# Two-block transformer kernel: compressed attention branch run beside the main attention, and the last two expert pairs added from on-chip results

## The chip, the cores and the metric
The kernel runs on one core of one Trainium2 chip. Its five engines run their own instruction streams: TensorE (PE), VectorE (DVE), ScalarE (ACT), GpSimd (POOL) and SyncE (SP, which here only starts transfers). The metric is the device time of one execution in microseconds; lower is better.

## The reference, cut to what matters
```python
# block 1, on x (512 tokens x 1024)
h = rmsnorm(x, g);  proj = h @ w_in          # q 512, k_c v_c k_s v_s k_w v_w 128 each, gate 24, rwkv, ...
kc = rmsnorm(compress(k_c)); vc = compress(v_c)   # 31 blocks of 32 tokens, stride 16: gelu(flat @ w1) @ w2
o  = g0 * softmax(q kc^T + bias) vc  +  g1 * attend(q, k_s, v_s)  +  g2 * attend(q, k_w, v_w)
x += merge(o, rwkv7(proj)) ;  x += conv_ffn(rmsnorm(x))
# block 2
x += mix(dsa_attention, gla)
h = rmsnorm(x)                                # router: one group of 4, the best 2 of its 8 experts
x += sum over 2 chosen experts e:  weight_e * (silu(h @ Wg[e]) * (h @ Wu[e])) @ Wd[e]   # 32 experts, width 256
```
With 512 tokens the selection of blocks in the second term keeps all blocks, so both attends are causal attention over 512 keys. The compressed branch is the first term of o.

## The kernel before
Everything is float32; a plain float32 matmul shows as two instruction records. Waits between engines are written by hand: `done(...)` names an event, `at(...)` is its semaphore value, and `K.take(ring, key)` hands out the tiles (or the PSUM banks) of a ring in turn and gives the event that freed the last holder. Each engine goes through its own list in order, so an instruction that waits holds up all behind it on that engine.

**Start.** Per block of 128 tokens t, ACT squares the row sums (`norm_square`), DVE scales the rows (`norm_row`), PE transposes them (`norm_turn`, L455) and DVE copies into hT (`norm_out`, L445). Then `nsa_tensor` projects raw 0 and 1 (k_c, v_c), head 0 (k_s), the values vs, then head 1 (k_w), vw and the gate rows, does the first layer of the compression ("hidden", 64 records with 62 columns of weights), and the four q heads (heads 2 to 5). Each head is normed by DVE copy, ACT square, a PE sum (L500), ACT Ln and Exp (L508, L511) and DVE (L517).

**Weights** go through a ring of three 2 MB tiles: kc, kw, w1 of k, w1 of v, q, lora, pairs 0 to 3 of RWKV; each load waits for the holder three before it.

**Compressed branch.** Then, on its own, the compressed attention: keys and values, 64 score records (L846), a softmax per token block (L997, L184, L1003, ACT L916), transposes (L852), 64 value records (L861) and 16 products into obT (L1020). All wait for it (`K.end(M.S)`), and only then does the attention start.

**Attention** has 64 units (branch, token block, head) in 32 steps m of two, and 3 steps more to drain: PE does the scores of step m (L575), the transposes of m-2 (L588) and the values of m-3 (L598); DVE adds the bias, negates and takes the extreme (L172), ACT does the Exp (L624), both copy transposes out. Three banks hold scores, two transposes, two values and one the side job. Pair (r, 4+r) of heads is used for rows 3 and 0, then for 2 and 1; four steps of fill belong to a side job: `side.fill(2)` at every step advances it by two yields on PE, ACT and DVE alike. The side job is the RWKV projections 0 to 10 (`rwkv_project_tensor`, L1180: four yields each, of two matmuls), before which PE turns the RWKV vectors, whose 11 small loads ACT starts after the compressed branch.

**Experts** (`moe_*`). Tokens are gathered into pairs of half tiles (64 slots for each of two experts): 16 base pairs and 8 "over" pairs for what exceeds 64 slots, whose loads and stores are skipped on chip if not used. In a loop over n, PE turns pair n (L3128), does down of n-3 (L3170), the hidden turn of n-2 (L3158) and up of n-1 (L3147). `ORDER` is two base pairs, one over pair, and so on. Results go from PSUM to y rows (L3339, L3206) and to DRAM (slot_out). At the end POOL gathers, for each token block and each of the two choices, the rows of slot_out (L212, 8 gathers of 512 KB), DVE adds each with its weight to x (L3368, 8), and SP stores x.

## Time and profile before

| what | value |
|---|---|
| median of 3 runs | 1808.05 us (1802.29 to 1808.42) |
| the profiled execution's own time | 1801.76 us |
| span of the profile, first to last instruction | 1800.0 us |
| PE / DVE / ACT / POOL busy | 1667.8 / 747.1 / 544.8 / 81.1 us |
| mean granted TensorE clock | 0.959 |
| share of PE in the chain of work that ended last | 88% |

All times in the rows are microseconds from the start of the span. "Granted clock" 1.00 is 2.4 GHz and 0.50 is 1.2 GHz. In a timeline row, "x16" is 16 instructions merged from the first's start to the last's end; the bracket gives the idle time of the engine before them and who ended it.

### The profile page before, as it was taken

Reading aid. Unit: us, or ns where it says so; the run is one execution under the profiler, and the core shown is the slowest. Engines: PE = TensorE matmul, PEld = TensorE weight load, DVE = VectorE, ACT = ScalarE, POOL = GpSimd, SP = SyncE. Lnnn points to the kernel's source line nnn. Section 1 sums busy time; section 2 is a strip of 40 time slices with the busy share of each in tenths; the row PEclk is TensorE's granted clock in tenths of the full one; section 3 lists DMA queues with packets and bytes.
Section 4 is the critical chain, followed back from the end, with each engine's and each line's share of the span. In section 5 each row is a group of like instructions: output and inputs, shape, how many; then the busy total and the mean of one; then the engine's idle time right before and its main releaser. Section 6 shows DMA issues by size and latency. Waiting matters only on the chain.

```text
span 1800.0 us, 24978 instructions
## 1 busy us (share of the span) xinstructions
PE 1667.8 (93%) x10385; PEld 1069.6 (59%) x10385; DVE 747.1 (42%) x1470; ACT 544.8 (30%) x959; POOL 81.1 (5%) x98
## 2 busy tenths in 40 slices
PE   6987999888999999999999999899999969999994
PEld 3645555557976677788888888344654753333331
DVE  2125334565353234554554552385434552122213
ACT  1242233532232123443442431450442411111110
POOL 0000000000000000010010100000000021000001
PEclk9996999998999999999999999999999979999997
DMA  5730130010021524224123141201021458999984
GB/s 168 201 96 13 36 129 1 1 48 3 4 96 47 187 69 132 94 94 138 50 93 129 36 135 52 95 8 47 1 97 45 155 206 308 390 399 381 388 333 164
DMA packets 124856, 228.12 MB, mean 127 GB/s; under 512 B 25196, under 2 KB 75894, under 8 KB 120648
## 3 DMA queue, kind: packets, MB, share of 16 engines
q1 hardware_dynamic: 113596, 202.19, 31.9%
q0 software_dynamic: 5728, 12.63, 2.1%
q10 hardware_dynamic: 5420, 11.71, 1.7%
q8 instruction: 82, 1.34, 0.3%
q14 instruction: 30, 0.25, 0.0%
HBM read 267.36 MB, written 21.01 MB: 160 GB/s over the span
## 4 chain that ended last, share of the span: by engine, by line
PE 88%; DVE 4%; ACT 4%; DMA 2%; issue 1%; POOL 0%; ACTq 0%; POOLq 0%; SPq 0%; DVEq 0%
PE bank L379 19%; PE bank L384 10%; PE bank L386 10%; PE bank L385 10%; PE bank L3147 9%; PE bank L1180 6%; PE bank L3170 5%; PE bank L598 3%; PE bank L1359 2%; PE bank L575 2%; PE bank L588 2%; PE bank L2633 1%; PE bank L3128 1%; PE bank L1404 1%; PE bank L1302 1%
## 5 line engine op out<-in xcount | busy, mean ns | idle before, releaser
L379 PE MATMUL bank<-hT,w 128*128 128x512 f32 (+4 forms) x640 | 204.3, 477 | 8.5 <-DVE dsa_tmp L487 7.5
L384 PE MATMUL bank<-h_hi,cut 128*128 128x512 f32 x464 | 184.4, 397 | 2.4 <-DVE h_lo L442 2.4
L385 PE MATMUL bank<-h_lo,cut 128*128 128x512 f32 x464 | 181.5, 391 | 0.0
L386 PE MATMUL bank<-h_hi,cut 128*128 128x512 f32 x464 | 181.3, 391 | 0.0
L379 PEld LDWEIGHTS bank<-hT,w 128*128 128x128 f32 (+3 forms) x640 | 98.8, 180 | 107.3 <-issue 96.8
L1799 DVE TENSOR_TENSOR cut<-w,cut 128x1024 fp32r<-128x1024 f32 x94 | 110.6, 1222 | 30.6 <-ACT cut L1792 30.6
L1792 ACT ACTIVATE cut<-w 128x1024 fp32r<-128x1024 f32 x94 | 94.0, 1047 | 68.5 <-PE bank L386 65.0
L1180 PE MATMUL bank<-hT,w 128*128 128x512 f32 x224 | 106.0, 612 | 7.2 <-ACT x_res L1195 6.9
L384 PEld LDWEIGHTS bank<-h_hi,cut 128*128 128x128 f32 x464 | 87.7, 189 | 22.2 <-DVE h_lo L442 2.7
L385 PEld LDWEIGHTS bank<-h_lo,cut 128*128 128x128 f32 x464 | 87.7, 189 | 19.8 <-issue 1.7
L386 PEld LDWEIGHTS bank<-h_hi,cut 128*128 128x128 f32 x464 | 87.7, 189 | 18.4
L2219 DVE SCALAR_TENSOR_TENSOR ffn_c<-ffn_u,conv_cols,ffn_c 128x512 f32<-128x512 f32 x88 | 66.1, 751 | 54.2 <-ACT ffn_c L2177 52.7
L3170 PE MATMUL bank<-wd,hT 128*64 128x512 f32 x384 | 87.6, 598 | 0.6 <-DVE hT L3344 0.6
L3147 PE MATMUL bank<-w,hgT 128*64 128x512 f32 x384 | 86.8, 601 | 0.0
L3350 DVE TENSOR_TENSOR hT<-hT,bank 128x256 f32<-128x256 f32 x24 | 10.1, 421 | 169.1 <-ACT hT L3227 169.1
L1180 PEld LDWEIGHTS bank<-hT,w 128*128 128x128 f32 x224 | 40.4, 193 | 53.8 <-issue 38.1
L379 PE MATMUL bank<-w,hT 128*128 128x128 f32 (+1 forms) x256 | 70.7, 434 | 0.9 <-PE bank L674 0.9
L624 ACT ACTIVATE nsa_p<-nsa_s,nsa_stat 128x512 f32<-128x512 f32 (+3 forms) x64 | 35.4, 554 | 113.9 <-DVE nsa_stat L172 102.9
L384 PE MATMUL bank<-cut,ffn_hi 128*128 128x512 f32 x176 | 68.7, 390 | 0.0
L386 PE MATMUL bank<-cut,ffn_lo 128*128 128x512 f32 x176 | 68.5, 389 | 0.0
L385 PE MATMUL bank<-cut,ffn_hi 128*128 128x512 f32 x176 | 68.5, 389 | 0.0
L172 DVE CUSTOM_DVE_ANT_0 nsa_s<-bank,nsa_bias 128x512 f32<-128x512 f32 (+3 forms) x64 | 28.9, 488 | 76.6 <-PE bank L575 76.6
(519 smaller groups left out, 2618.9 us busy)
## 6 DMA issues: line engine op xcount, KB each, us to landing
wd<-in_w_exp_down SPq DMA_DIRECT2D x48, 1024.0 KB
w<-in_w_exp_gate SPq DMA_DIRECT2D x48, 512.0 KB, 9.5
w<-in_w_exp_up SPq DMA_DIRECT2D x48, 512.0 KB, 11.2
w<-in_w_up SPq DMA_DIRECT2D x22, 1024.0 KB, 7.6
w<-in_w_in SPq DMA_DIRECT2D x6, 2048.0 KB, 8.6
slot_out<-n_h ACTq DMA_DIRECT2D x24, 512.0 KB
w<-in_w_in SPq DMA_DIRECT2D x9, 1024.0 KB, 8.6
w<-in_w_out SPq DMA_DIRECT2D x4, 2048.0 KB, 7.9
```

Source lines behind the costliest of these rows:

```text
L379: i = pe.matmul(out, lhs(k), rhs(k), start=(k == 0), stop=(k == n - 1))
L384: pe.matmul(out, lhsT[0], rhs[0], start=start, stop=False)
L385: pe.matmul(out, lhsT[0], rhs[1], start=False, stop=False)
L386: return pe.matmul(out, lhsT[1], rhs[0], start=False, stop=stop)
L575: last = pe.matmul(out, B.q(h)[:, i * P:(i + 1) * P], B.k(h)[:, 0:w], start=True, stop=not masked)
L598: last = pe.matmul(b[:, h * DH:(h + 1) * DH], A.pt[n % 4][:, j * P:(j + 1) * P], A.branches[br].v(h, j), start=(j == 0), stop=(j == i))
L1180: i = pe.matmul(b[:, :], v[:, k, col:col + P], hT[:, k, :], start=(k == 0), stop=(k == KD - 1))
L1792: act.activation(cut_views(C, key)[0], src, ACT.Copy).then_inc(*K.done(C.S.act, C.name, "cut high", key))
L1799: dve.tensor_tensor(lo, src, hi, ALU.subtract).then_inc(*K.done(C.S.dve, C.name, "cut", key, frees=[weights] if key in C.last else []))
L2219: dve.scalar_tensor_tensor(c[:, :], u[:, tap:tap + S], M.cv[:, tap, col:col + 1], c[:, :], ALU.mult, ALU.add).then_inc(*done(M.S.dve, "ffn ...
L3147: m = pe.matmul(out[own, :, :], t[:, k, own], w[side][:, :, i, :], start=(k == 0), stop=(k == KD - 1), skip_group_check=True)
L3170: i = pe.matmul(b[own, :], ht[:, k, own], w[side][:, k, half * 512:(half + 1) * 512], start=(k == 0), stop=(k == 1), skip_group_check=True)
```

## The change
1. The first norm keeps the rows as they are: PE multiplies each 128x128 piece of x with a diagonal of the row scales (`first_norm_turn`), and DVE multiplies the bank with the gain, held as columns, while copying to hT. The vs projection of block t is done between the norm's turns; its weight columns, and the identity, are loaded ahead of the rest. The activation table of Sqrt is loaded ahead.
2. The loads of kw and of the first w1 are started before the eight shifting copies of raw; the RWKV rows are loaded at the start. Bias and pe transposes and the windows come earlier in the lists of PE and DVE.
3. "hidden" goes in two interleaved groups, one for k (output partitions 0 to 63) and one for v (64 to 127), 256 columns each.
4. The compressed branch is padded to 32 blocks, done for two token blocks at a time (2 x 16 score matmuls, 2 x 4 transposes, 8 value matmuls), and is a side job of 20 yields ahead of the RWKV projections. The norm of q head 5 (Ln, Exp, product) is in it too. The attention waits for the q heads that it reads and for the skewed bias, no longer for the whole stage.
5. `ORDER` ends with over pair 23, then base pairs 14 and 15. The results of these two aren't stored: they are multiplied by their slot's weight and split into a high and a low float32r part, and PE adds them to the tokens by a 0/1 matrix (`back`) built on DVE (18 operations, one per n) and 2 x 4 transposes: 32 matmuls into all 8 banks. Their rows in slot_out are set to zero early (2 stores of 512 KB by SP). The eight gathers wait for position 21, not 23, and go to the tiles of the over pairs.
6. Of the eight final additions DVE does five; ACT scales and GpSimd adds (2,0), (3,0) and (3,1). Eight additions of half rows from PSUM (`add_late`) are new.

```diff
+        dve.wait_ge(K.at(N.name, "scale", t), K.at("ident"))
+        dve.tensor_scalar(N.diag[t][:, :], K.c("ident"), N.st[:, 4 * t + 3:4 * t + 4], ALU.mult).then_inc(*K.done(N.S.dve, N.name, "row", t))
...
+        dve.tensor_tensor(N.out[:, f, t * P:(t + 1) * P], norm_bank(K, N, t, half), spread(N.gainT[:, f], P), ALU.mult).then_inc(
...
+        pe.wait_ge(K.at(N.name, "row", t), before)
+        for j in range(4):
+            f = half * 4 + j
+            i = pe.matmul(b[:, j * P:(j + 1) * P], K.x[:, t, f * P:(f + 1) * P], N.diag[t][:, :])
...
-    A.bias_ready = lambda: K.end(M.S)
+    A.bias_ready = lambda: K.at("nsa", "bias skewed")
...
-        B.ready = lambda: K.end(M.S)
+        B.ready = lambda h: [K.at("nsa", "normed", 2 + h % NR), K.at("nsa", "vs", "out"), K.at("nsa", "vw", "out")]
...
+    for half in range(2):
+        b, before = K.take(ring, "compressed", "score", half)
+        pe.wait_ge(before, at("compressed", "key", 1))
+        for j in range(2):
+            i = ROW_ORDER[2 * half + j]
+            for r in range(NR):
+                m = pe.matmul(b[:, (j * NR + r) * DH:(j * NR + r + 1) * DH], M.qT[:, r, i * P:(i + 1) * P], C.key[:, :])
+        m.then_inc(*done(C.S.pe, "compressed", "score", half))
...
+        b, before = K.take(ring, "compressed", "turn", half)
+        pe.wait_ge(before, at("compressed", "prob", half))
+        for q in range(4):
+            m = pe.transpose(b[:, q * P:(q + 1) * P], C.p[half][:, q * P:(q + 1) * P], K.c("ident"))
...
+        b, before = K.take(ring, "compressed", "value", i)
+        pe.wait_ge(before, at("compressed", "copied", n // 2), at("compressed", "v", 3))
+        for q in range(2):
+            lo = (n % 2 * 2 + q) * P
+            m = pe.matmul(b[:, q * 256:(q + 1) * 256], C.pT[n // 2][:, lo:lo + P], C.v[:, :])
...
+    head_log_scalar(act, K, M, 5)
+    head_log_scalar(act, K, C, 0, DH)
+    head_exp_scalar(act, K, M, 5)
+    head_exp_scalar(act, K, C, 0, DH)
...
+        act.wait_ge(at("compressed", "less", half))
+        act.activation(C.p[half], C.p[half], ACT.Exp).then_inc(*done(C.S.act, "compressed", "prob", half))
...
+    head_norm_vector(dve, K, M, 5, M.qT[:, 3, :], M.gains[:, 0:1])
...
+    for g in range(NG):
+        rows, cols = slice(g * DH, (g + 1) * DH), slice(g * NB, (g + 1) * NB)
+        dve.scalar_tensor_tensor(C.key[rows, cols], raw[rows, cols], C.gain[rows, :], e[rows, cols], ALU.mult, ALU.mult).then_inc(
...
+            over(0)
...
+        dve.tensor_tensor(s, K.place.get(("compressed", "score", half), K.banks[0])[:, :],
...
+        dve.tensor_reduce(mx, heads(s), ALU.max).then_inc(*done(C.S.dve, "compressed", "max", half))
...
+        dve.tensor_tensor(heads(s), heads(s), spread(mx, NB), ALU.subtract).then_inc(*done(C.S.dve, "compressed", "less", half))
...
+        dve.wait_ge(at("compressed", "value", i), at("compressed", "coef", n // 2))
+        dve.tensor_tensor(M.o[:, i, :].rearrange("p (g r d) -> p r g d", g=NG, r=NR),
...
+    first_norm_turn(pe, K, K.n1, 0)
+    b, before = K.take("banks", "nsa", "vs")
+    for t in range(TT):
+        if t + 1 < TT:
+            first_norm_turn(pe, K, K.n1, t + 1)
+        pe.wait_ge(before, at("weights", "nsa vs"), at("n1", "out", t, 1))
+        i = values(b, v, 3 * P, t)
+    i.then_inc(*done(S_.pe, "nsa", "vs"))
+    pe.wait_ge(at("weights", "nsa kc"))
...
-        pe.wait_ge(at("weights", "nsa w1", j), at("nsa", "window", j, 1))
-        sums(pe, b[0:NB, j * 256:(j + 1) * 256], lambda k: wj[:, :, k], lambda k: v1[:, k, :], CB // 2).then_inc(
...
+    pe.wait_ge(before, at("nsa", "window pad"), [at("weights", "nsa w1", j) for j in range(2)], at("nsa", "window", 1, NG - 1))
+    for k in range(CB // 2):
+        for j in range(2):
+            i = pe.matmul(b[j * DH:(j + 1) * DH, 0:CHID], wj[j][:, :, k], v1[j][:, k, :], start=(k == 0), stop=(k == CB // 2 - 1))
...
-    for i in range(TT):
-        b, before = K.take("banks", "nsa", "cmp turn", i)
-        pe.wait_ge(before, at("nsa", "cmp prob", i))
-        for g in range(NG):
-            m = pe.transpose(b[:, g * P:(g + 1) * P], M.pc[i][:, g * NR:(g + 1) * NR, :].rearrange("p h n -> p (h n)"), K.c("ident"))
...
+    load_first_layer(0)
...
-ORDER = [n for i in range(NPAIR - NBASE) for n in (2 * i, 2 * i + 1, NBASE + i)]
+ORDER = [n for i in range(NPAIR - NBASE - 1) for n in (2 * i, 2 * i + 1, NBASE + i)] + [NPAIR - 1, NBASE - 2, NBASE - 1]
+NLATE = 2
+STORED = NPAIR - NLATE
+LATE_FROM, LATE_STEPS = 4, 9
+LATE_TURN = [LATE_FROM + LATE_STEPS * u + 7 for u in range(NLATE)]
 SIDES = slice(0, HB), slice(HB, P)
+SHARED_ADDS = [(2, 0), (3, 0), (3, 1)]
+OWN_ADDS = [(1, 0), (1, 1), (2, 1)]
...
+    sp.wait_ge(at("moe", "over cleared"))
+    for u in range(NLATE):
+        n = ORDER[STORED + u]
+        sp.dma_start(M.ys[n * P:(n + 1) * P, :], M.clear[u][:, :]).then_inc(*K.landed(M.none_set[u], "moe", "no rows", u))
...
+        for t in range(TT):
+            i = pe.transpose(b[:, t * P:(t + 1) * P], M.late_at[:, 0, t, :], K.c("ident"))
...
+        for t, half, (b, before) in places:
+            pe.wait_ge(before if u == 0 else None, at("moe", "late", "low", u, half))
+            for i in range(2):
+                m = pe.matmul(b[:, :], M.back[:, u, t * P:(t + 1) * P], M.late[u][i][:, half * 512:(half + 1) * 512], start=(u + i == 0),
+                              stop=(u + i == NLATE))
...
+    for t, j in SHARED_ADDS:
+        act.wait_ge(at("moe", "final", t, j))
+        act.activation(M.final[t][j], M.final[t][j], ACT.Copy, scale=M.weight[j][:, t:t + 1]).then_inc(*done(S_.act, "moe", "final scaled", t, j))
...
+    for u in range(NLATE):
+        for side in range(2):
+            dve.tensor_scalar(M.rel[:, u, side, :, :], pos, -1.0, ALU.mult, float(ORDER[STORED + u] * P + side * HB), ALU.add).then_inc(
...
+        dve.tensor_scalar(M.late[u][0][:, 0:512], bank("moe", "down", STORED + u, 0)[:, :], M.w_slot[:, u:u + 1], ALU.mult).then_inc(
...
+        dve.scalar_tensor_tensor(M.late[u][1][:, cols], bank("moe", "down", STORED + u, half)[:, :], M.w_slot[:, u:u + 1], M.late[u][0][:, cols].bitcast(F32),
...
+                i = dve.tensor_tensor(M.late_at[:, j, :, SIDES[side]], spread(K.c("slot_no"), TT, 1), spread(M.rel[:, u, side, j, :], HB), ALU.is_equal)
...
+            i = dve.tensor_tensor(M.late_at[:, j, :, :], M.late_at[:, j, :, :], spread(M.weight[j], P), ALU.mult)
...
+        i = dve.tensor_tensor(M.late_at[:, 0, :, :], M.late_at[:, 0, :, :], M.late_at[:, 1, :, :], ALU.add)
...
+        dve.tensor_scalar(M.back[:, u, :], b[:, :], 0.0, ALU.is_gt).then_inc(*done(S_.dve, "moe", "back", u))
+        yield
+        dve.tensor_reduce(M.w_slot[:, u:u + 1], b[:, :], ALU.add).then_inc(*done(S_.dve, "moe", "slot weight", u, frees=[("moe", "turn back", u)]))
...
+            dve.tensor_tensor(K.x[:, t, cols], K.x[:, t, cols], bank("moe", "late", t, half)[:, :], ALU.add).then_inc(
...
+        if n - LATE_FROM in (0, LATE_STEPS):
+            side.jobs.append(late_weights((n - LATE_FROM) // LATE_STEPS))
+        side.fill(1)
+        if n == NPAIR + 1:
+            add(0, 0)
+            add(0, 1)
+            late_low(0, 1)
+    late_low(1, 1)
+    for t, j in OWN_ADDS:
+        add(t, j)
...
+        add_late(t)
...
+    pool.wait_ge([at("moe", "y stored", n) for n in range(STORED - 2, STORED)], [at("moe", "no rows", u) for u in range(NLATE)], at("moe", "up done", ORDER.index(NPAIR - 1)), at("moe", "places"))
...
-        s, before = K.take("down weights", "final", t)
-        pool.wait_ge([at("moe", "y stored", n) for n in range(NPAIR - 2, NPAIR)], before, at("moe", "places"))
         for j in range(2):
-            pool.gather(s[:, j, :], M.ys[:, :], M.posi[:, j, t:t + 1]).then_inc(
-                *K.landed(M.fin[t], "moe", "final", t, *(("first",) if j == 0 else ())))
...
+            pool.gather(M.final[t][j], M.ys[:, :], M.posi[:, j, t:t + 1]).then_inc(*K.landed(M.fin[t][j], "moe", "final", t, j))
+    for t, j in SHARED_ADDS:
+        pool.wait_ge(at("moe", "final scaled", t, j), at("moe", "x", t, 0) if j else None)
+        pool.tensor_tensor(K.x[:, t, :], K.x[:, t, :], M.final[t][j], ALU.add).then_inc(*done(M.S.pool, "moe", "x", t, j))
...
+    v, w_in = weight_view(t0, 512), rows_of(K.w["w_in"])
+    x_rows(0)
+    sp.dma_start(K.consts[:, 0:P], K.consts_dram[:, 0:P]).then_inc(*K.landed(K.ident_in, "ident"))
+    x_rows(1)
+    sp.dma_start(v[:, :, 3 * P:4 * P], w_in[:, :, COL_VS:COL_VS + P]).then_inc(*K.landed(K.vs_in, "weights", "nsa vs"))
+    x_rows(2)
+    x_rows(3)
+    sp.dma_start(v[:, :, 0:3 * P], w_in[:, :, COL_KC:COL_KC + 3 * P]).then_inc(*K.landed(K.w_in[t0.name], "weights", "nsa kc"))
+    sp.dma_start(K.consts[:, P:], K.consts_dram[:, P:]).then_inc(*K.landed(K.const_in, "consts"))
...
```
(The norm of q head 5 and the RWKV vectors leave their old places with it. `head_log_scalar` and `head_exp_scalar` are the two halves of the old Ln and Exp helper.)

## Rows read from the trace of the kernel before

**Rows 1.** Windows: us, busy us of PE, PEld, DVE, ACT, POOL, granted clock, DMA share, GB/s
```profile
128.00:163.00 35.00, 22.55 (x180) 17.57 (x180) 19.78 (x74) 9.57 (x14) 0.17 (x3) 0.50 0.09 21
163.00:200.00 37.00, 35.22 (x138) 18.00 (x139) 10.53 (x35) 10.55 (x33) 0.00 (x0) 0.93 0.22 57
```

**Rows 2.** Timeline (start us, us, engine, line, what) of PE: hidden, q projections, last sums
```profile
78.59 15.73 PE L379 MATMUL bank<-w,cmp_win 128*62 128x256 f32 x64 [2.01 <-DVE cmp_win L950]
94.25 14.00 PE L379 MATMUL bank<-hT,w 128*128 128x512 f32 x32
...
116.67 7.03 PE L379 MATMUL bank<-hT,w 128*128 128x512 f32 x16
...
129.96 2.02 PE L500 MATMUL bank<-rw_mixed,consts 128*128 128x512 f32 x2
```

**Rows 3.** Timeline of PE, scores of attention steps 0, 8, 10, 24 and 31
```profile
159.16 2.08 PE L575 MATMUL bank<-ksT,qT 64*128 64x512 f32 x4 [0.64 <-PE bank L861]
...
210.16 0.92 PE L575 MATMUL bank<-ksT,qT 64*128 64x384 f32 x4
...
223.09 0.92 PE L575 MATMUL bank<-ksT,qT 64*128 64x384 f32 x4
...
307.46 0.92 PE L575 MATMUL bank<-kwT,qT 64*128 64x384 f32 x4
...
326.19 0.70 PE L575 MATMUL bank<-kwT,qT 64*128 64x256 f32 x4
```

**Rows 4.** Timeline of the end: down of the last pair and what follows
```profile
1770.88 3.65 PE L3170 MATMUL bank<-wd,hT 128*64 128x512 f32 x16 [0.61 <-DVE hT L3344]
...
1774.57 0.60 ACT L3206 ACTIVATE n_h<-bank 128x512 f32<-128x512 f32 x1 [4.09 <-PE bank L3170]
...
1777.34 0.96 POOL L212 DMA_INDIRECT wd<-slot_out,posi  x1 [79.61 <-DMA slot_out<-n_h]
...
1794.23 2.61 DVE L3368 SCALAR_TENSOR_TENSOR x_res<-wd,moe_s,x_res 128x1024 f32<-128x1024 f32 x2 [1.34 <-DMA wd<-slot_out,posi]
```

**Rows 5.** Timeline, work like that which is moved or added
```profile
46.72 5.52 PE L379 MATMUL bank<-w,hT 128*128 128x128 f32 x48
...
132.73 1.28 ACT L511 ACT_TABLE_LOAD   x1
...
163.84 0.72 ACT L624 ACTIVATE nsa_p<-nsa_s,nsa_stat 128x512 f32<-128x512 f32 x1 [10.91 <-issue]
...
313.39 0.69 DVE L746 TENSOR_TENSOR att_o<-bank,coef 128x512 f32<-128x512 f32 x1
```

**Rows 6.** Timeline of PE and SP: norm, first projections, q load
```profile
18.99 1.97 PE L455 MATMUL bank<-consts,n_h 128*128 128x128 f32 x8 [1.04 <-DVE n_h L434]
...
21.95 22.29 PE L379 MATMUL bank<-hT,w 128*128 128x512 f32 x48 [0.99 <-DVE hT L445]
...
52.07 7.03 PE L379 MATMUL bank<-hT,w 128*128 128x512 f32 x16
...
74.11 22.35 SPq L205 DMA_DIRECT2D w<-in_w_in  x12
```

**Rows 7.** Chain that ended last: start us, us, what; attention's end, experts
```profile
334.97 0.70 DVE obT L749
...
1406.24 0.24 PE bank L385
...
1748.49 7.02 PE bank L3147 x32
```

**Rows 8.** Windows, while the q weights are loaded (columns as in the first)
```profile
82.00:84.00 2.00, 2.00 (x8) 1.37 (x7) 0.00 (x0) 0.00 (x0) 1.57 (x3) 0.78 1.37 218
```

**Rows 9.** DMA queues (packets, MB, share): 74 to 88 us, and 1400 to end
```profile
q1 hardware_dynamic: 8320, 2.10, 88.2%
...
q10 hardware_dynamic: 2448, 8.91, 5.5%
```

**Rows 10.** Instruction groups of GpSimd: busy us, mean ns | idle before it
```profile
L2241 POOL TENSOR_TENSOR ffn_c<-ffn_c 128x512 f32<-128x512 f32 x22 | 28.4, 1290 | 305.2 <-ACT ffn_u L2181 305.2
```

More of the change, by code:

```diff
@@ L1024, in nsa_vector @@
-    dve.wait_ge(K.end(M.S))
+    head_raw_vector(dve, K, M.C, 0, DH)
+    dve.wait_ge(at("nsa", "vc"), at("compressed", "v zero"))
+    for j in range(4):
+        at_ = (slice(NB * j, NB * (j + 1)), slice(j * DH, (j + 1) * DH))
+        dve.tensor_copy(M.C.v[at_], bank("nsa", "vc")[at_]).then_inc(
+            *done(S_.dve, "compressed", "v", j, frees=[("nsa", "vc")] if j == 3 else []))
+    rwkv_vectors_vector(dve, K)
+    dve.wait_ge(at("nsa", "bias stored"))
     side = Side()
-    side.jobs.append(rwkv_project_vector(dve, K, range(11)))
+    side.jobs += [compressed_vector(dve, K), rwkv_project_vector(dve, K, range(11))]
@@ L3172, in down, with turn_back @@
             i.then_inc(*done(S_.pe, "moe", "down", s, half, frees=[("weights", "down", s, side) for side in range(2)] if half else []))
+    def turn_back(u):
+        b, before = K.take("banks", "moe", "turn back", u)
+        pe.wait_ge(before, at("moe", "late weights", u))
+        for t in range(TT):
+            i = pe.transpose(b[:, t * P:(t + 1) * P], M.late_at[:, 0, t, :], K.c("ident"))
+        i.then_inc(*done(S_.pe, "moe", "turned back", u))
     for n in range(NPAIR + 3):
@@ L3203, in down @@
     def down(n):
+        if n >= STORED:
+            u = n - STORED
+            act.wait_ge(at("moe", "down", n, 1), at("moe", "slot weight", u), at("moe", "turned", NPAIR - 1, 1))
+            act.activation(M.late[u][0][:, 512:D], bank("moe", "down", n, 1)[:, :], ACT.Copy, scale=M.w_slot[:, u:u + 1]).then_inc(
+                *done(S_.act, "moe", "late", "high", u, 1))
+            return
         yb = M.y[n % 2]
@@ L3216, in over @@
     def over(n):
[L3217 removed]
+        last = [m for m in range(n) if not is_base(m)]
+        act.wait_ge(at("moe", "up done", last[-1]) if last else [at("moe", "h stored", t) for t in range(TT)], at("moe", "tile experts"), at("moe", "over cleared"),
+                    [at("moe", "no rows", u) for u in range(NLATE)])
         experts = [over_expert(act, K, n, side) for side in range(2)]
```

489 lines of the change are left out of this document (292 added, 197 removed).

## The prediction
> **What bounds the kernel now.** I read the chain that ended last first: TensorE is most of it, so a change counts where PE is idle, slow or given less to do. The windows then show where that is. From 128 to 163 us PE is busy 22.55 of 35 us at a granted clock of 0.50, the 1.2 GHz level [rows 1]: that is the compressed branch, alone, a chain of small PE, DVE and ACT operations. The timeline gives its borders: the last q projection ends at 123.7 us [rows 2], the attention's first scores start at 159.16 [rows 3]. The attention is PE-bound: with the side job two steps take 12.93 us (210.16 to 223.09), without it seven take 18.73, 2.68 each [rows 3]. PE sets the pace of the experts too. The tail is not PE's: down of the last pair ends at 1774.5, and the other 25.5 us are a store, eight gathers, the last additions and the store of x [rows 4].
>
> **Start, up to the q projections.** The vs projection (64 records at 5.52/48 = 0.115 us [rows 5], 7.4 us) is done between the turns. The first turn now starts at some 7.4 us, an estimate: before, the last of four rounds of 3.0 us started at 18.99 [rows 6], the first so at 10; a table load of 1.28 us [rows 5] and most of a row scaling are gone, and x comes ahead of the constants. From there PE has 4 x 1.97 + 7.4 = 15.3 us, so raw 0 starts at 22.7, not 21.95, but three projections later (22.1 us) and with the pe transposes (0.3) head 1 starts at 45.1 instead of 52.07 [rows 6]: 7.0 saved. From head 1 to the end of the gate rows it is 22.0 us as before, and 0.9 for the sum of head 0, moved here: 68.0. Bias and gate products take 1.4 us; their waits and the windows are no longer in the way (before, 4.5 us from 74.11 to 78.59), so hidden starts at 69.4. Its 64 records took 15.73 us [rows 2]. In two output halves they should overlap as the experts' do: 32 records of 512 columns on 64 output columns take 7.02 us [rows 7], 0.22 each, where 16 full-width ones take 7.03 [rows 2], 0.44 each. I take 7.5 us, nearest to the experts' form, bounds 7 and 15.7. Hidden ends at 76.9. But the q weights still wait for the gate rows' tile: started at 74.11 [rows 6], 2.10 MB at 218 GB/s [rows 8, 9] is 9.6 us, with 1.3 to start 10.9. Now that is 68.0 + 10.9 = 78.9, and this wait ends last. The q projections start at 79.0 instead of 94.25: **15.2 us saved**. Bounds: hidden without overlap, 85.1, 6 less; the skewed bias (2 MB), now loaded beside the q weights, up to 4 less.
>
> **From the last q projection to the attention.** Before, 123.7 to 159.16: 35.5 us. Now what stays ahead of the first scores is the DVE copy, the square and the PE sum of head 5, which lay around 129.96 [rows 2]: 6.5 us. **29.0 us saved.** ACT's RWKV loads go to the start, where ACT waits for PE anyway (5 us of issues; if they came late, the copy of raw 0 and the windows would, and these have 20 us of room).
>
> **What the attention pays for it.** PE gets 32 score records (0.115 us each: 3.7), 8 transposes (0.13: 1.1) and 16 value records of 256 columns (0.22: 3.5): 8.3 us. Then waits. In step 0 ACT has two table loads (1.28 each), two Ln and two Exp, 4.5 us, behind two Exp of the attention (0.72 each and the read of the sum) [rows 5]. The keys need them, PE's first compressed scores at step 2 need the keys, and behind these on PE is all of step 3. Counted through, PE gets past at 9.0 us after its first scores instead of 4.5. In steps 2 and 3 DVE has bias, max, difference and sum of 512 columns (0.69 each [rows 5]) on top of some 2 us of its own, 4 us against PE's 3.6. I take 4.9 us of waits in all; bounds 0 (all hidden) and 12 (one turn too late at each of ten steps). So steps 0 to 9 take 26.8 + 8.3 + 4.9 = 40 us. Then 22 steps with projections, 11 x 12.93 = 142.2, and 7.0 from step 32 to the last obT [rows 3, 7]. Sum 189.2 against 335.7 - 159.2 = 176.5: **12.7 us lost**. The projections are the same and start ten steps later; 64 of 70 yields are used, so nothing drains behind. Up to the end of the attention: 15.2 + 29.0 - 12.7 = **31.5 us**. Behind it nothing is changed until the experts.
>
> **Experts and tail.** The last over pair is now directly behind another, with one set of weight tiles for both. ACT's queue moved 8.91 MB [rows 9]: 16 stores of 0.52 and one gain of 0.52, so no over pair is loaded with these inputs and it costs nothing. The weights of down 23, now a base pair, are started when down 21 ends, 12 us ahead of use: 2.1 MB at the gathers' rate (4.2 MB in 16.9 us) is 8.4 us, beside the first gathers more: a stall of 0 to 4, taken as 0. The 8 transposes (1.1 us) delay PE. The zero stores (1 MB, 4 us) are hidden behind the routing's DVE chain; uncovered they delay the first token gather by as much. The 18 DVE operations (0.3 to 0.7 us) lie in PE's 7 us of up, where DVE is idle; uncovered 9 us. The gathers start behind down 21 (it ends 12.0 us before down 23 starts, at 1758.9) as they did behind down 23 (1774.5 to 1777.34 [rows 4], 2.8): 1761.7. The last landed 16.9 us after the first was issued; beside the down weights I take 19.5, bounds 16.9 and 25.3: 1781.2. Then ACT scales (1.1), GpSimd adds 1024 columns (2 x 1.29 = 2.6 [rows 10]), DVE adds two halves (1.4), and the store takes 3.2 as before: 1789.5. The other arm: DVE has the high and low parts at 1776.2, PE the 32 products of 0.24 [rows 7] at 1782, DVE three additions (3.9) and eight halves (5.5) at 1785.6, and 3.2: 1788.8. So 1789.5 + 1.1 = 1790.6: **9.4 us saved**.
>
> One price no row has: GpSimd's additions never overlap DVE's in this trace, they alternate [rows 10]. The Trainium skill ("GPSIMD Engine Reference", "Specifications") says that GpSimd's SBUF interface is shared with VectorE and contends with its instructions of two SBUF inputs, as three of the additions here are; no run here shows it, and by it rival 3 would come instead of the forecast.
>
> **Sum.** 1801.76 (the profiled execution's time; its span 1800.0) - 31.5 - 9.4 = 1760.9. The median shown is 6.3 us above that execution, which lies beside the lowest of the three runs; from the median it is 1767.2. I predict 1765.
>
> **Rivals.**
> 1. *The side chain paces the attention.* Each of the first ten steps waits a turn around PE, DVE and ACT, and PE, idle in between, stays at 1.2 GHz. For: one side bank, whose every use waits for another engine; the clock was 0.50 in the old branch [rows 1]. Against: 2.7 us of attention lie between. Price: waits of 12 instead of 4.9, and of 35 us of PE work 10 more: 17, so 1782.
> 2. *The start gains less.* Hidden does not overlap, or the q weights come later: 6, so 1771.
> 3. *GpSimd and DVE take turns at the end.* 3 x 2.6 + 3.9 = 11.7 us from 1776.2, then a pair of halves (1.4), the store (3.2), the transposes (1.1): 1793.6, 3 more, so 1768. For: both read x and gathered rows. Against: the gathers space GpSimd's work out.
> 4. *Slower.* The clock stays at 1.2 GHz through the attention: each us of PE work at full clock costs one more. It decides if that covers over 43 us of the attention's 175, some 13 steps. Against: in 163 to 200 the clock was 0.93 [rows 1], back soon after PE was busy. In full: 1765 + 150 = 1915.
> 5. *More saved.* The side job's waits are hidden: 5, so 1760, and by the profiled execution's level 1756.
>
> **How the numbers follow.** Forecast 0.46, rival 3 0.10, rival 1 0.14, rival 2 0.12, rival 5 0.12, rival 4 0.02, and 0.04 for what lies between 1785 and no gain. Range 1750 to 1782: it holds all but rival 4, the rest and half of rival 1, with the 6 us between levels of runs. Faster by over 0.5% (9 us, what a measurement of this kernel can tell) means under 1799: all but rival 4 and part of the rest, 0.95; same 0.02; slower 0.03.
>
> **What would show it.** In the profile after: head 1's matmuls at 45; hidden 7 to 8 us long from 69; q projections at 79; the first attention scores at 115 and step 10's some 40 us later; the last obT at 304; from the end of the last down to the end of the span some 15 us, not 25.5. I am wrong if hidden takes 15 us, if step 10 comes over 50 us after step 0, if more or less than 1438 us lie between the last obT and the end of the last down, or if the last gather lands over 25 us behind the first issue.

## The result and the profile after

The changed kernel takes 1786.53 us, median of four executions (1784.59 to 1789.02), the kernel before beside it 1807.15 (1802.29 to 1808.42); the ratio is 0.9892, 95% interval 0.9869 to 0.9914. That is faster by 20 us, over the bound of 9 us, and half of the 41 us forecast: 1765 was forecast and the range ended at 1782.

The profiled execution of the changed kernel has a span of 1784.2 us, 15.8 less than that of before. Where these went is seen in TensorE's timeline (start us, us, engine, line, operation), which answers to [rows 2], [rows 3] and [rows 6]:

```profile
23.74 7.03 PE L382 MATMUL bank<-hT,w 128*128 128x512 f32 x16
32.96 14.00 PE L382 MATMUL bank<-hT,w 128*128 128x512 f32 x32 [2.19 <-ACT vs L1076]
47.12 7.13 PE L382 MATMUL bank<-hT,w 128*128 128x512 f32 x16
...
71.54 7.20 PE L1016 MATMUL bank<-w,cmp_win 128*64 128x256 f32 x64
88.47 16.68 PE L382 MATMUL bank<-hT,w 128*128 128x512 f32 x32 [9.72 <-DMA w<-in_w_in]
...
113.78 7.03 PE L382 MATMUL bank<-hT,w 128*128 128x512 f32 x16
...
128.76 2.08 PE L631 MATMUL bank<-ksT,qT 64*128 64x512 f32 x4
```

Hidden (L1016) took 7.20 us instead of 15.73 and started early. But behind it TensorE stood 9.72 us for the q weights, and head 1 starts at 47.12 instead of 45.1. Later in the same timeline, scores of steps 10 and 31, and the last writes of obT:

```profile
169.77 0.92 PE L631 MATMUL bank<-ksT,qT 64*128 64x384 f32 x4
...
313.62 0.70 PE L631 MATMUL bank<-kwT,qT 64*128 64x256 f32 x4
```

```profile
326.05 0.69 DVE L803 TENSOR_TENSOR obT<-obT,att_o 128x512 f32<-128x512 f32 x1
```

The first ten steps take 41.0 us (169.77 - 128.76; 40 forecast). The 21 from there to step 31 take 143.9, or 13.7 for two, instead of 12.93. The page's groups say for what (busy us, mean ns of one | idle us ahead of it, and what ended it):

```profile
L1336 PE MATMUL bank<-hT,w 128*128 128x512 f32 x224 | 103.4, 609 | 14.7 <-ACT x_res L1349 14.7
```

In the kernel before the same group waited 6.9 us for that copy. In the windows (columns as in [rows 1]) the granted clock from 128 to 163 us is 0.71 with 31.67 of 35 us busy, not 0.50 with 22.55 [rows 1]. Within that stretch it is 0.50 up to 137 us and again from 145 to 149 us, and 1.00 from 153 us on:

```profile
128.00:163.00 35.00, 31.67 (x171) 23.46 (x169) 19.11 (x64) 17.85 (x48) 0.17 (x3) 0.71 0.00 1
163.00:200.00 37.00, 34.60 (x173) 20.91 (x173) 17.52 (x50) 11.76 (x37) 0.00 (x0) 1.00 0.13 32
...
145.00:149.00 4.00, 4.00 (x20) 3.88 (x21) 0.33 (x2) 0.00 (x0) 0.00 (x0) 0.50 0.00 0
153.00:157.00 4.00, 4.00 (x32) 2.98 (x30) 1.56 (x9) 2.65 (x9) 0.00 (x0) 1.00 0.00 0
```

The end, timeline of all engines, answers to [rows 4]:

```profile
1762.87 3.65 PE L3332 MATMUL bank<-wd,hT 128*64 128x512 f32 x16 [0.61 <-DVE hT L3593]
...
1766.45 7.70 PE L3359 MATMUL bank<-late,late_back 128*128 128x512 f32 x32
...
1767.98 1.28 DVE L3580 SCALAR_TENSOR_TENSOR x_res<-norm_gain,moe_s,x_res 128x1024 f32<-128x1024 f32 x1
1768.37 9.76 POOL L3652 TENSOR_TENSOR x_res<-x_res,over 128x1024 f32<-128x1024 f32 x3 [4.89 <-ACT over L3428]
1769.36 3.24 DVE L3580 SCALAR_TENSOR_TENSOR x_res<-hT,moe_s,x_res 128x1024 f32<-128x1024 f32 x1
1772.53 3.40 DVE L3580 SCALAR_TENSOR_TENSOR x_res<-over,moe_s,x_res 128x1024 f32<-128x1024 f32 x1
1775.85 4.86 DVE L3588 TENSOR_TENSOR x_res<-x_res,bank 128x512 f32<-128x512 f32 x8
```

Of VectorE's three additions the first takes 1.28 us; the two that lie wholly beside GpSimd's take 3.24 and 3.40. GpSimd's one by one:

```profile
1768.37 3.14 POOL L3652 TENSOR_TENSOR x_res<-x_res,over 128x1024 f32<-128x1024 f32 x1 [4.89 <-ACT over L3428]
1771.48 3.36 POOL L3652 TENSOR_TENSOR x_res<-x_res,over 128x1024 f32<-128x1024 f32 x1
1774.98 3.15 POOL L3652 TENSOR_TENSOR x_res<-x_res,over 128x1024 f32<-128x1024 f32 x1
```

The six end in turn, at 1769.26 (VectorE), 1771.51 (GpSimd), 1772.60, 1774.84, 1775.93 and 1778.13: each of VectorE's 1.09 us after GpSimd's, each of GpSimd's 2.20 to 2.25 after VectorE's, as if only one of the two engines worked at a time. From the end of the last down matmul (1766.5) to the end of the span are 17.7 us, where before they were 25.5.

The account, from the two profiles (us):

| stretch | before | forecast | changed kernel |
|---|---|---|---|
| first scores of the attention | 159.2 | 115.0 | 128.8 |
| from there to the last obT | 176.5 | 189.2 | 198.0 |
| last obT to end of the last down | 1438.9 | 1440 | 1439.8 |
| from there to the end of the span | 25.5 | 15.0 | 17.7 |
| span | 1800.0 | 1759.1 | 1784.2 |

Of the 25.1 us missing, 13.8 are in the first row and 8.8 in the second.

### The profile page after: what moved, and what is told of

The parts are those of the page before. It is cut to its first block, busy times and chain, and to the rows that moved or that the text cites. A ratio compares the mean times of both kernels' runs of the same rounds, so it can differ in the third digit from the quotient of the medians.

```text
span 1784.2 us, 24941 instructions
## 1 busy us (share of the span) xinstructions
PE 1664.2 (93%) x10359; PEld 1069.9 (60%) x10359; DVE 753.6 (42%) x1468; ACT 540.0 (30%) x957; POOL 91.0 (5%) x103
## 4 chain that ended last, share of the span: by engine, by line
PE 87%; ACT 4%; DVE 3%; issue 2%; DMA 2%; ACTq 1%; SPq 0%; DVEq 0%; POOLq 0%
PE bank L382 17%; PE bank L387 10%; PE bank L389 10%; PE bank L388 10%; PE bank L3309 9%; PE bank L1336 6%; PE bank L3332 5%; PE bank L1506 3%; PE bank L654 2%; PE bank L631 2%; PE bank L2780 1%; PE bank L3290 1%; PE bank L1551 1%; PE bank L644 1%; PE bank L1449 1%
## 5 line engine op out<-in xcount | busy, mean ns | idle before, releaser
L1336 PE MATMUL bank<-hT,w 128*128 128x512 f32 x224 | 103.4, 609 | 14.7 <-ACT x_res L1349 14.7
L1336 PEld LDWEIGHTS bank<-hT,w 128*128 128x128 f32 x224 | 41.4, 193 | 59.8 <-issue 43.6
```

Source lines behind the costliest of these rows:

```text
L1336: i = pe.matmul(b[:, :], v[:, k, col:col + P], hT[:, k, :], start=(k == 0), stop=(k == KD - 1))
```

## Experiments

Each was timed beside the kernel before on the same chip. An edit shifts the line numbers behind it by one to six, so the changed kernel's L1336 (the side matmuls) is L1340 or L1341 in some of the rows.

**1 and 2. What holds the q weights up.** The bias load behind them, or the LoRA load behind them:

```diff
+    if H.name == "nsa":
+        pool.wait_ge(K.at("weights", "nsa q"))
     skew = bass.AP(tensor=H.bias_dram.tensor, ...
```
```diff
-    sp.wait_ge(before)                                # LoRA weights
+    sp.wait_ge(before, K.at("weights", "nsa q"))
```

> The changed kernel with one wait more: GpSimd issues the skewed load of the bias table (2 MB, at 76.35 us in the changed kernel) only when the q weights have landed. Theory A (the bias load shares the DMA engines with the twelve 64-column parts and pieces of the q load; in the kernel before it was issued some 82 us, behind the last q part, and each part took 5.0 us, in the changed one the last parts took 9.0 and 11.7 us): every q part lands about 5 us after its issue, the last at 81 to 83 us instead of 88.4, and the first q projection starts there; the engine then pauses about 3 us instead of 9.7, its clock does not fall, and the first 32 records take 14.0 us instead of 16.7. Attention starts 8 to 10 us earlier than 128.8 us, near 119.5, and the time falls by 8 to 10 us, to about 1777 us. Theory B (the LoRA weights that SyncE issues at 78.8 us, or the issue of the parts on SyncE itself, make it late): the q weights still land near 88 us and the time stays within 1 us of 1786.5.

> The changed kernel with one wait more: SyncE issues the LoRA weights (1 MB, at 78.78 us) and all behind them only when the q weights have landed. Theory B (these loads take the bandwidth): the q weights land at 81 to 83 us and the time falls by 8 to 10 us. Theory A (the bias load takes it, and the LoRA load stands behind the q parts in the same queue): the last q part lands at 87 to 88.5 us, attention starts within 1 us of 128.8 us, the time stays within 2 us of 1786.5. If SyncE's own issue were the limit, nothing would change here either, and the run with the late bias would tell.

With the bias load late: 1780.34 us (1779.60 to 1782.80), ratio 0.9860 (0.9831 to 0.9888). Its profile:

```profile
80.77 15.70 PE L382 MATMUL bank<-hT,w 128*128 128x512 f32 x32 [3.40 <-DMA w<-in_w_in]
```

First scores at 120.1, 8.7 us earlier, near the 119.5 of theory A. Of the 8.7 us 1.4 are an earlier start of this execution (hidden starts at 70.17 instead of 71.54), 6.3 the shorter wait, and 1.0 the faster first 32 matmuls. That the clock would not fall was wrong: they took 15.70 us, not 14.0. The time is 6 us below the changed kernel's, where 8 to 10 were expected, and the two intervals (0.9831 to 0.9888, 0.9869 to 0.9914) overlap, so the reading rests on the profile. The LoRA load late: 1784.30 us, ratio 0.9887 (0.9853 to 0.9921), but here theory A failed: the q weights landed at 81.65 in its profile, with the bias load where it was. And its four times fall in two pairs, 1780.4 and 1780.9, 1787.7 and 1788.4. So the landing had two values that neither theory had.

**3. Projections half a step later, as before the change.** A place is one yield of the side work; a step takes two.

```diff
-    side.jobs += [compressed_tensor(pe, K), rwkv_project_tensor(pe, K, range(11))]
+    side.jobs += [compressed_tensor(pe, K), lone_step(), rwkv_project_tensor(pe, K, range(11))]
```
(`lone_step` yields once; the same on ScalarE and VectorE.)

> The changed kernel with one empty place more in the list of side work, between the compressed branch and the projections, on all three engines: the projections come half a step later, as they stood in the kernel before (one place, for the turned vectors, then the projections). Theory P (a projection ends at the end of a step, and ScalarE's copy of the only side bank stands behind the next step's three exponentials and a copy; TensorE waits 1.9 us for it, where it waited 0.7 us): the wait in front of the side matmuls that follow a copy falls from 1.9 to 0.7 us, two steps with a whole projection take 12.9 us instead of 13.4 to 14.1, and attention ends 8 to 12 us earlier counted from its first scores, so the time falls to 1775 to 1779 us. Theory Q (the steps are longer because the compressed branch and its loads share engines and banks with them): two steps still take 13.4 to 14.1 us, and the time stays within 3 us of 1786.5.

1772.43 us (1769.80 to 1775.36), ratio 0.9810 (0.9779 to 0.9841). The group of side matmuls in its page:

```profile
L1340 PE MATMUL bank<-hT,w 128*128 128x512 f32 x224 | 104.1, 603 | 6.9 <-ACT x_res L1353 6.9
```

The waits are 6.9 us again, two steps take 12.93 (seven of the nine pairs from 172 to 288 us), the attention 189.5 us: the 189.2 of the forecast. Theory P held, Q fell. Here too the q weights landed early (81.93), with nothing near them changed; the attention's 8.5 us are the part that this edit explains.

**4. The kernel before, its projections half a step later.** One `yield` more behind the turned vectors.

> The kernel before, with one empty place more behind the turned vectors at the head of its side work, on all three engines, so that the projections end at the ends of steps, as they do in the changed kernel. Nothing else of the change is in it. Theory P (the place of the copy in the step): two steps with a whole projection take 13.4 to 14.1 us instead of 12.9, the 22 steps take 8 to 12 us more, and the time rises to about 1817 us. Theory Q (the compressed branch beside attention is what makes them longer): 12.9 us as before, and the time stays within 2 us of 1807.

The wrong sign: 1797.77 us (1794.84 to 1800.85), ratio 0.9959 (0.9946 to 0.9972), 8 us faster. In its page the side matmuls waited 1.9 us in all:

```profile
L1181 PE MATMUL bank<-hT,w 128*128 128x512 f32 x224 | 103.8, 610 | 1.9 <-ACT x_res L1197 1.9
```

So "a projection must not end with a step" is not the rule. Steps come in pairs, a wide one (two scores of 512 or 384 columns) and a narrow one (128 or 256). In the changed kernel a projection ends with a narrow step, and the next is wide. Its timeline there (ScalarE and TensorE):

```profile
239.48 0.72 ACT L680 ACTIVATE nsa_p<-nsa_s,nsa_stat 128x512 f32<-128x512 f32 x1 [6.01 <-DVE nsa_stat L175]
...
240.20 0.71 ACT L680 ACTIVATE nsa_p<-nsa_s,nsa_stat 128x512 f32<-128x512 f32 x1
...
240.90 0.57 ACT L687 ACTIVATE nsa_t<-bank 128x512 f32<-128x512 f32 x1
241.38 0.58 ACT L1349 ACTIVATE x_res<-bank 128x512 f32<-128x512 f32 x1
...
242.01 3.70 PE L1336 MATMUL bank<-hT,w 128*128 128x512 f32 x8 [1.88 <-ACT x_res L1349]
```

The copy that frees the only side bank stands in ScalarE's queue behind two exponentials and a turned copy of 512 columns, and these wait for the step's scores. In this run a projection ends with a wide step and its copy stands behind narrow operations. That made a theory P2: what stands ahead of the copy in ScalarE's queue sets the wait. Runs 6 and 7 test it.

**5 to 8. The changed kernel again; the copy one place earlier; a whole step later; all additions on VectorE.** The copy one place earlier:

```diff
-        for _ in range(KD // 2):
+        for _ in range(KD // 2 - 1):
             yield
         act.wait_ge(at("rw mixed", q), ...)
         act.activation(K.p1[q % 3][:, 1:S + 1], ...    # the copy, L1349
+        yield
```
A whole step later: `lone_step` of run 3 yields twice. All additions on VectorE:
```diff
-SHARED_ADDS = [(2, 0), (3, 0), (3, 1)]
-OWN_ADDS = [(1, 0), (1, 1), (2, 1)]
+SHARED_ADDS = []
+OWN_ADDS = [(1, 0), (1, 1), (2, 0), (2, 1), (3, 0), (3, 1)]
```

> The changed kernel once more, unchanged. In its first profile the q weights landed at 88.4 us; in the profile of the kernel with the projections half a step later, whose loads stand where they stood, they landed at 81.9 us. Theory C (the landing of this load varies from one execution to the next, with the bias load and the LoRA load behind it): this profile has the last q part anywhere from 81 to 89 us, and where it lands at 82 us attention starts at 120 to 121 us instead of 128.8 and the span is 5 to 8 us shorter. Theory D (it is a matter of the kernel alone): 88 us again, attention at 128.8 us, span within 2 us of 1784. By either the attention stretch stays 198 us long with 14.7 us of waits for ScalarE's copy.

> The changed kernel with ScalarE's copy of a finished projection one place earlier in its side work: in the place in which TensorE issues the last two matmuls of it, thus behind this step's exponentials and ahead of the next step's. Theory P2 (the wait is the exponentials that stand ahead of the copy: three operations on 512 columns give 1.2 to 1.9 us): TensorE no longer waits for it at all, 14.7 us of waits over the ten projections go, attention takes 183 to 184 us instead of 198.0, and the time is 1768 to 1774 us. A rival (ScalarE now blocks ahead of the exponentials until the projection ends, and the turns two steps later come late): waits for the exponentials take the place of the waits for the copy, attention stays above 190 us.

> The changed kernel with two empty places ahead of the projections, a whole step. Theory P as first put (a projection must not end at a step's end) says nothing changes against the changed kernel: waits of 14.7 us, attention 198 us. Theory P2 (the width of the step that follows decides: after an odd step comes one on 512 or 384 columns, whose three operations on ScalarE stand ahead of the copy; after an even one a narrow one on 128 or 256): waits as in the kernel before with one place more, 0.2 to 0.5 us each, 2 to 5 us in all, attention 186 to 189 us, the time 1772 to 1777 us.

> The changed kernel with all eight final additions on VectorE again. Theory E (the three on GpSimd slow the two that VectorE makes beside them from 1.28 us to 3.24 and 3.40 us, so that both orders end at the same time: 1767.98 + 6 x 1.28 = 1775.7 us against 1775.85): the tail behind the last down matmul stays at 17.7 us within 0.6, and the time within 1 us. Theory F, the forecast's (GpSimd takes three additions off VectorE): three more additions of 1.28 us on VectorE, the tail is 3.8 us longer.

The changed kernel again: 1785.35 us (1784.45 to 1788.42), ratio 0.9884 (0.9864 to 0.9905), a wait of 9.35 us for the q weights, first scores at 127.2: the slow landing again, which settled nothing between C and D by itself.

The copy earlier: 1764.80 us (1758.76 to 1769.72), ratio 0.9754 (0.9720 to 0.9788). A whole step later: 1773.61 us (1771.45 to 1779.21), ratio 0.9824 (0.9799 to 0.9850). Their groups, in this order:

```profile
L1336 PE MATMUL bank<-hT,w 128*128 128x512 f32 x224 | 101.2, 598 | 0.0
```
```profile
L1341 PE MATMUL bank<-hT,w 128*128 128x512 f32 x224 | 101.7, 600 | 3.0 <-ACT x_res L1354 3.0
```

No wait, and 3.0 us of waits; the attention takes 179.3 and 186.3 us. P as first put fell, P2 held. The first is 4 us better than P2 said; 2.2 of them are the same 224 matmuls at 101.2 us instead of 103.4. The two times hold more than this edit: in the profile of the whole step the q weights landed early (82.86), in that of the copy late (89.86), and two of the copy's four executions, of which there is no trace, are 10 us shorter than the other two.

All additions on VectorE: 1786.53 us, ratio 0.9887 (0.9868 to 0.9906), and the same tail, 17.6 us:

```profile
1766.98 1.28 DVE L3580 SCALAR_TENSOR_TENSOR x_res<-norm_gain,moe_s,x_res 128x1024 f32<-128x1024 f32 x1
1768.36 1.28 DVE L3580 SCALAR_TENSOR_TENSOR x_res<-hT,moe_s,x_res 128x1024 f32<-128x1024 f32 x1
1769.56 5.25 DVE L3580 SCALAR_TENSOR_TENSOR x_res<-over,moe_s,x_res 128x1024 f32<-128x1024 f32 x4
1774.73 4.87 DVE L3588 TENSOR_TENSOR x_res<-x_res,bank 128x512 f32<-128x512 f32 x8
```

Theory E held, F fell: GpSimd's three additions bring nothing. ScalarE's three scalings are gone here too, but in the changed kernel they ended at 1770.4, ahead of the addition of 3.40 us.

**9. The last q part held until the bias load.** By now the profiles could be sorted by the order of two issues. In the changed kernel's timeline GpSimd issues the bias load, SyncE the eighth and last q part (256 KB):

```profile
76.35 0.96 POOL L208 DMA_DIRECT2D nsa_bias<-nsa_dram  x1 [3.37 <-DMA nsa_dram<-nsa_row]
76.77 1.14 SPq L208 DMA_DIRECT2D w<-in_w_in  x1
```

and its DMA issues say how long that part took (count, KB each, us to landing):

```profile
w<-in_w_in SPq DMA_DIRECT2D x1, 256.0 KB, 11.7
```

In run 3 the part was issued first:

```profile
75.84 1.15 SPq L208 DMA_DIRECT2D w<-in_w_in  x1
76.48 0.96 POOL L208 DMA_DIRECT2D nsa_bias<-nsa_dram  x1 [4.14 <-DMA nsa_dram<-nsa_row]
```
```profile
w<-in_w_in SPq DMA_DIRECT2D x1, 256.0 KB, 6.0
```

```diff
+            if key == ("weights", "nsa q") and n + 1 == len(parts(t)):
+                sp.wait_ge(at("nsa", "bias stored"))
             sp.dma_start(out, src).then_inc(...)
```

> The changed kernel with one wait more: SyncE issues the eighth and last part of the q weights (256 KB) only when the bias row has been stored, which is what GpSimd's 2 MB bias load waits for too, so the two are issued together. In the seven profiles of the changed schedule so far the last part came 0.4 to 0.9 us ahead of the bias load in three, and took 5.9 to 6.1 us, and level with it or up to 0.5 us behind it in four, and took 11.2 to 11.7 us. Theory R (the order of these two issues decides): the last part takes 11 to 12 us in this profile, the q weights land near 87 to 88 us, TensorE waits 9 to 10 us, attention starts at 127 to 129 us, and the times of all executions lie close together near 1786 us. Theory S (the landing varies by itself, whatever the order): an even chance of a last part of 6 us, the q weights at 82 us and times spread from 1779 to 1788 us.

1783.97 us (1782.64 to 1787.60), ratio 0.9882 (0.9861 to 0.9903). Issued at 76.46, 0.08 us behind the bias load (76.38), the part took

```profile
w<-in_w_in SPq DMA_DIRECT2D x1, 256.0 KB, 11.5
```

and TensorE waited 9.53 us. The part was 0.62 us later than in run 3 and landed 6.1 us later (76.46 + 11.5 against 75.84 + 6.0). With this run and the next the nine profiles in which the two issues are close read:

| last q part against the bias load | us to landing |
|---|---|
| 0.69, 0.64, 0.50 us ahead (runs 2, 3, 7) | 6.1, 6.0, 6.0 |
| 0.13 us ahead (run 6) | 11.3 |
| 0.08, 0.41, 0.42, 0.42, 0.43 us behind (runs 9, 10, 5, first profile, 8) | 11.5, 11.1, 11.3, 11.7, 11.2 |

The order sorts all nine: 0.13 us ahead is not enough, 0.50 is. In the kernel before it was 0.90 (80.54 against 81.44), and the part took 5.1.

This is less than theory R asked for. The edit did not move the part: the seventh part went at 75.09 us and the eighth 1.37 us later, as in the changed kernel (75.40 and 76.77) and in run 3 (74.48 and 75.84), so the row had been stored before the queue came to it. Run 9 is a ninth case of the same kernel, and theory S gave its outcome an even chance. Its attention took 194.5 us, not 198.0, and its times spread from 1782.6 to 1787.6, around 1784. So the order goes with the landing time; that it is the cause is not shown. What run 1 shows is that without the bias load beside it the part takes 5.6 us.

The profiles do say what moved. Counted from the first issue of the q load, the eighth part goes after 6.4 to 6.7 us in all of them, but the bias load, which waits for the 20 KB bias row to land in DRAM, after 6.2 to 6.7 in the six slow landings and 7.0 to 7.15 in the three fast. In the kernel before it went after 7.3 us. The row's store itself is issued 2.15 us after the q load's first part in the changed kernel (72.27 against 70.12) and was 3.25 us after it before (77.36 against 74.11): the change brought the bias load closer by making the row earlier.

**10. ScalarE's loads of the RWKV rows late.** `rwkv_rows_scalar(act, K)` moved from ahead of the first copy to behind the tanh.

> The changed kernel with ScalarE issuing the eleven loads of the RWKV rows behind the tanh of the compressed branch (82 us), where it is idle, instead of ahead of its first copy. Theory: its first copy starts at 27.7 us (the end of its other issues) instead of 32.3 us, TensorE's 2.2 us wait for it ahead of the next projections is gone, all up to the gate rows comes 2.1 us earlier, and the time is 1 to 3 us shorter, less than this measurement can hold for certain: the profile decides, by the start of the second projection at 30.8 us instead of 32.96. The rival, the forecast's (ScalarE waits for TensorE anyway): nothing changes.

1782.87 us (1780.22 to 1786.84), ratio 0.9871 (0.9849 to 0.9894). ScalarE's first copy starts at 27.50 instead of 32.31, and the three projections run on without a gap:

```profile
23.58 20.77 PE L382 MATMUL bank<-hT,w 128*128 128x512 f32 x48
...
44.50 7.13 PE L382 MATMUL bank<-hT,w 128*128 128x512 f32 x16
```

Head 1 starts at 44.5 instead of 47.12. The landing of the q weights was the slow one (waited for until 85.29). The interval of the ratio overlaps that of the changed kernel, so here too the profile decides, not the time.

**11. The kernel before with the copy one place earlier.** The edit of run 6, alone.

> The kernel before with the copy one place earlier, and nothing of the change. Theory P2 says that the waits of 6.9 us (ten of 0.69) go, and that attention takes no more than the 170.1 us of the kernel before with one place more (176.5 us in the kernel before), so the time is 6 to 9 us shorter, near 1800 us; the gain of the earlier copy would then be no matter of the change. If it were tied to the compressed branch, the attention stretch would stay at 176.5 us.

A miss: 1804.86 us (1802.11 to 1808.92), ratio 1.0000 (0.9987 to 1.0012), waits of 6.9 us and an attention of 176.6 us as before. There a projection ends in the middle of a step, and on ScalarE nothing stands between its two places in a step, so the earlier place is the same place in the queue. The 0.69 us a piece are the copy itself (0.60) and its signal: they go only if a step's other matmuls lie between the end of a projection and the next one.

**12. Together:** the edits of runs 1, 6, 8 and 10.

> The changed kernel with the bias load behind the q weights, ScalarE's copy one place earlier, the RWKV rows loaded behind the tanh and all eight additions on VectorE. From the runs: first scores at 118 us (128.8 less 8.7 for the q weights and 2.1 for the copy), attention 179.3 us, from its end to the last down matmul 1439 to 1444 us, tail 17.6 us: a span of 1754 to 1759 us, a time of 1755 to 1761 us. A rival (what is saved early is partly given back in the middle, as in the two runs whose middle took 1443 to 1445 us): up to 1765 us.

1760.04 us (1758.17 to 1761.68), ratio 0.9742 (0.9725 to 0.9759): 26 us less than the changed kernel, and the lowest median of all. Its profile has first scores at 119.4, an attention of 182.0, a middle of 1439.3 and a tail of 17.6 us. First scores and attention are 1.4 and 2.7 us over what was expected, both by TensorE's clock: the first 32 q matmuls took 17.07 us where run 1 took 15.70, and the first ten steps 43.8 us at a mean granted clock of 0.69 where run 6 took 41.0 at 0.81.

## Why the prediction was wrong

Right were: the first turn at 7.4 us (6.98); hidden in two overlapping halves, 7.5 us (7.20); the first ten steps, 40 us (41.0); the middle, unchanged; the gap from the last q projection to the first scores, from 35.5 to 8.0 us (6.5 forecast; TensorE waits 3.8 of it for ScalarE's square of head 5); the clock, 1.00 from 153 us on, so rival 4 did not come. The 41.0 us are right in part by luck. Rival 1 came by half: TensorE waited only 3.2 us for VectorE in the ten steps, where 4.9 were taken and rival 1 had 12, but it ran at 0.50 of the clock for most of the first 24 us, which rival 1 said and the forecast's terms did not hold. The same ten steps took 39.2 us at a mean granted clock of 0.83 in run 9 and 43.8 at 0.69 in run 2, against 41.0 at 0.76. That is why the attention took 200.8 us in run 2 (all of its 2.8 more), and half of why it took 194.5 in run 9.

Steps that failed, the two large ones first:

1. **The q weights, "2.10 MB at 218 GB/s ... is 9.6 us, with 1.3 to start 10.9".** They took 18.4 us from the end of the gate rows (70.0) to 88.4: 7.5 us more, where the bound given was 4. And TensorE, idle for 9.7 us, came back at a lower clock: in the windows 0.56 from 83 to 88.4 and 0.50 from 88.4 to 92 us, so the first 32 matmuls took 16.68 us instead of 14.00, and the q projections 2.9 more. Rival 2 named the place and priced it at 6; it was 10.4.

   The step took the bias load for a share of bandwidth, "now loaded beside the q weights"; it had been beside them before too, issued at 81.44 while their last part landed at 85.6, but 0.90 us behind that part. Run 1 shows that the bias load is what costs: held back, it leaves a wait of 3.4 us instead of 9.7, and all four times (1779.6 to 1782.8) lie below all eight of the changed kernel (1784.5 to 1789.0, with run 5's). Nine profiles go with a matter of order: 6 us for the last part if it is issued 0.5 us or more ahead of the bias load, 11 to 12 if nearly level or behind (run 9's table). No run set the order and left the rest alone, so this is argued, not shown. The margin is under a microsecond, so the same kernel could fall on either side: the four times of run 2, and those of run 6 (1769.7, 1769.5, 1760.1, 1758.8), fall in pairs, though one execution of each has a trace.

2. **The attention, "11 x 12.93 = 142.2 ... The projections are the same and start ten steps later".** The work is the same, its place in the steps is not. The compressed branch takes 20 places, an even number, and the turned vectors, which took one, are gone, so every projection ends with a narrow step and ScalarE's copy comes behind a wide one's exponentials. This cost 14.7 - 6.9 = 7.8 of the 8.8 us: run 3 moves the place back by a yield and gives the 189.5 us, and runs 4, 6 and 7 give the rule. I priced a duration measured at one alignment of two loops as if it belonged to the work.

3. **"ACT's RWKV loads go to the start, where ACT waits for PE anyway".** I asked what the 5 us of issues delay and named the copy of raw 0, with 20 us of room. The copy of vs comes first, and it frees the bank for the next projection: 2.2 us (run 10).

4. **The tail, "GpSimd adds 1024 columns (2 x 1.29 = 2.6)".** They took 9.76 / 3 = 3.25 us and slowed VectorE's beside them from 1.28 to 3.3, so VectorE's three took 7.95 us (1767.98 to 1775.93) where 3.9 were taken. This is rival 3, turns and price: the six additions end one after the other and take 10.15 us from the first's start to the last's end (it said 11.7), and the tail is 2.7 us over the 15.0 (it said 3). By the same ends GpSimd's own part of each is some 2.2 us, an estimate, so the price of 2.6 was not too low; the turns were missing. Nor did the gathers set the end, as the forecast had it (19.5 us): ScalarE scaled the last of its three rows at 1769.23, so they had landed within 15.5 us of the first issue at 1753.76. What the runs show is stronger than what the rival said, since moving the additions back changes nothing (run 8): none of the tail's gain of 7.8 us comes from them. That leaves the two pairs combined on chip and the early gathers, which were not run apart. The Trainium skill ("GPSIMD Engine Reference", "Specifications") names a shared interface to SBUF and contention with VectorE's instructions of two SBUF inputs; the trace agrees (both engines read x and a gathered row), and the eight late additions, which read one input from PSUM, take 4.86 us, their first 2.3 beside the end of GpSimd's, and 4.87 without it.

The terms of the first row add up: 2.0 (item 3, up to the gate rows) + 7.5 + 2.9 (item 1) + 1.5 (the gap) = 13.9.

**What stays open.** The expert part of the change was not run alone. From the last obT to the last down matmul the profiles read 1438.2 to 1444.6 us with nothing changed there; against the changed kernel, runs 1, 3 and 7 gave 3.6, 4.8 and 3.8 us back in it and run 6 1.5, run 12, which came to it earliest, none. Why is open. And the profiled executions differ by 15.8 us where the medians differ by 20.6.

## What to carry to other kernels

When work on one engine is threaded through another loop, the time of a step holds only for that alignment: look in the trace at what stands ahead of the copy that frees the shared bank, and put the copy behind the last matmul and ahead of the next step's own work (here 198.0 to 179.3 us, with one moved `yield`; in the kernel before, whose projections end between the two places of one step, the same edit gave nothing). When a load moves forward, list what is issued beside it in every queue, to the microsecond, and tie the order by a wait where another large load comes near; a wait added to the load that nobody needs yet cost nothing, and the four times of run 1 lie within 3.2 us, where those of runs 2 and 6 spread over 8 and 11. And do not price elementwise work given to GpSimd by what either engine takes alone: here three additions moved to it slowed VectorE's own by as much as they saved.

## What the runs showed of the hardware

A 256 KB load took 6.0 to 6.1 us if issued 0.50 to 0.69 us ahead of a 2 MB load from another engine's queue, and 11.1 to 11.7 us if issued from 0.13 ahead to 0.43 behind (nine profiles, the order not set by itself in any). Additions of two SBUF operands of 1024 columns took 1.28 us on VectorE alone, 3.24 to 3.40 beside GpSimd, whose own took 3.14 to 3.36; the ends of the six alternate, 1.09 us behind the other engine's for VectorE's and 2.20 to 2.25 for GpSimd's. After a pause of 3.4 to 9.7 us TensorE's granted clock was at its lower level, 0.50 or 1.2 GHz, for a while: the next 32 matmuls took 15.70 us (after 3.40) and 16.68 (after 9.72) instead of 14.00, but 17.07 in run 12 after only 3.60. After 2.19 to 2.34 us 32 matmuls took 14.00 in the changed kernel and run 7, but 15.65 in run 6 after 2.23, at a granted clock of 0.57 in their first 4 us. So the length of the pause alone does not give the price.
